# A hybrid decoder layer on eight cores: w_up streamed by row blocks, its last four blocks multiplied unsplit, and loads, the bias table and splits reordered

## The chip, the cores and the metric

The kernel runs on the 8 cores of one Trainium2 chip. Every core computes the output of its own 64 tokens and reads all weights itself; nothing is exchanged between cores. The metric is device time in microseconds (us) of the slowest core, as the median of several executions.

## The reference

One decoder layer, batch 1, 512 tokens, width 1024. Cut to what matters:

```
h   = rmsnorm(x, g_mix_pre);  u, q, k, v = split(h @ w_in)          # w_in 1024 x 2048
y_pool = rmsnorm(pool_mixer(u, w_pool, pool_scale), g_pool_out)     # trailing means over 2, 4, 8, 16 tokens
y_attn = rmsnorm(attention(q, k, v, rel_bias), g_attn_out)          # 8 heads of 64, T5 bias on the logits
x   = x + rmsnorm(concat(y_pool, y_attn) @ w_out, g_mix_post)       # w_out 1024 x 1024
h   = rmsnorm(x, g_mlp_pre)
ff  = square(relu(h @ w_up)) @ w_down                               # w_up 1024 x 4096, w_down 4096 x 1024
x   = x + rmsnorm(ff, g_mlp_post)
```

All in float32. The block-sparse selection takes every past key block here (two blocks of 256, top 3), so the attention is causal and dense.

## The kernel before

**Units of weights.** All weights come in units of 1 MB: 0 to 7 are w_in (128 rows of 2048 columns each), 8 to 11 w_out, 12 to 27 w_up, 28 to 43 w_down. SyncE's queue (SP) issues nearly all of their transfers in one fixed order. w_in and w_up pass through `raw`, a ring of five 1 MB slots, and are split there: ScalarE writes the rounded 16-bit high part (`in_hi`, `up_hi`, L439 and L445), VectorE the 16-bit rest (`in_lo`, `up_lo`, L604 and L612). A product then takes three 16-bit passes (high by high, high by rest, rest by high). w_out and w_down are not split: they land where they are used and are multiplied in float32. A raw slot is free for the unit five places later once VectorE has split what it holds; SP waits for that on the semaphore `unit_lo_done` (`through_raw`, L304).

**Slots.** The split halves live in 15 places of 1 MB: twelve slots of `split`, and, once their first contents are dead, the rest part of `hT`, the keys and the values (`FREED`, L49). `slot_free` (L223) says which earlier matmuls must be over before ScalarE may write a place.

**w_up before.** A unit is two row blocks of 128 rows by one quarter (1024 columns) of w_up, moved as two transfers of 512 KB. All 16 units are split, as 32 pairs of 1024-column instructions. `up(g)` (L975) multiplies one quarter at a time into one PSUM bank; then `relu_op` on ScalarE, `turn_hidden` on TensorE and `hidden_turned` on VectorE turn that quarter of the hidden values for `down` (L1002). The w_down transfers wait for `unit_used`, which counts w_up units multiplied, the last five for raw slots.

**Order of the work.** Each engine has a hand-written order. TensorE: turning and scaling x, then per row block of w_in the keys (L816), queries (L826) and u (L832); values (L849); scores (L857); the pooling mixer; probabilities turned (L863), values weighed (L876, after a first zero matmul L872); w_out (L903); `fill` (L789), matmuls without use that keep the engine busy while the norm is worked out; then up, down and the last norm. After row block 2 of w_in one matmul (L839) makes the 8 rows of the bias table along a diagonal and one (L793, `post_row`) spreads the gain row of the post norm.

**The bias table.** VectorE copies the 8 x 256 values (L671), GpSimd's queue writes them to DRAM (L397) as eight rows of 1 KB and then gathers from there, for each of 128 partitions, four runs of 192 values (L402) into `bias`; VectorE adds them to the scores (L628) and takes the maxima.

**Around it.** GpSimd's queue also loads x_own, pool_m and wp (L382 to L384). VectorE between 60 and 100 us alternates maxima, `normalize`, norms and `up_lo`; ScalarE alternates exponentials, copies out of PSUM and `up_hi`.

## Time and profile before

| | |
|---|---|
| median of 3 runs | 171.27 us (171.04 to 171.33) |
| the profiled execution's own time | 172.03 us |
| its span, slowest core (core 5) | 170.2 us |
| spans of cores 0 to 7 | 168.5, 166.6, 165.1, 167.5, 165.5, 170.2, 165.5, 168.1 us |
| busy, core 5 | TensorE 149.3 (88%), VectorE 83.8 (49%), ScalarE 81.8 (48%), GpSimd 20.4 us (12%) |
| moved by DMA, core 5 | 49.71 MB, mean 292 GB/s |

Busy time is the sum of an engine's instructions. TensorE is busy in nearly every slice until about 143 us and then waits between short bursts; VectorE and ScalarE are nearly idle from 122 us on. The rate of the transfers over the span is the view that tells where the last bytes are held up.

### The profile page before, as it was taken

The page shows a single profiled execution, that of the slowest core. Times are in us where ns is not written, and L with a number is a line of the kernel's source. Part 1 is how long each engine was busy: PE and PEld are TensorE (multiplying, and loading weights), DVE is VectorE, ACT ScalarE, POOL GpSimd, SP SyncE. Part 2 cuts the span into 40 slices and gives each one's busy share as a digit, 9 for nine tenths or more (in the row PEclk, how much of TensorE's full clock was granted, in tenths as well). Part 3 has the DMA queues.
Part 4 walks back from the last instruction along what each step waited for, and adds up shares of the span by engine and source line. Part 5 has one row for each costly group of instructions (what it writes and reads, how often), then busy time and mean ns, then how long its engine had stood idle before and what let it go on. Part 6 is the DMA issues. An engine that isn't in the chain of part 4 may idle for free.

```text
span 170.2 us, 2393 instructions; the slowest of 8 cores (165.1 to 170.2 us)
## 1 busy us (share of the span) xinstructions
PE 149.3 (88%) x915; PEld 71.1 (42%) x915; DVE 83.8 (49%) x114; ACT 81.8 (48%) x111; POOL 20.4 (12%) x48
## 2 busy tenths in 40 slices
PE   7896893999999999999999997999999998674850
PEld 2486331334444534452554584545553331111210
DVE  0034936779700329998689969799401100000011
ACT  3575909968007138879598648999311000000010
POOL 6448200020200003030000330100000000000010
PEclk9999998799999999999999999999999999999998
DMA  4999999999999999889999999999999999999702
GB/s 165 273 297 328 314 326 351 354 313 327 353 263 338 352 298 256 217 200 269 194 312 314 268 245 393 285 365 316 296 306 348 364 321 348 348 350 346 298 3 62
DMA packets 10594, 49.71 MB, mean 292 GB/s; under 512 B 1298, under 2 KB 1379, under 8 KB 7640
## 3 DMA queue, kind: packets, MB, share of 16 engines
q1 hardware_dynamic: 10060, 48.41, 89.5%
q0 software_dynamic: 384, 1.01, 2.2%
q10 hardware_dynamic: 140, 0.15, 0.3%
q8 instruction: 7, 0.11, 0.2%
q14 instruction: 3, 0.02, 0.1%
HBM read 49.29 MB, written 0.27 MB: 291 GB/s over the span
## 4 chain that ended last, share of the span: by engine, by line
PE 43%; issue 35%; DMA 11%; SPq 4%; DVE 2%; ACT 1%; POOL 1%; POOLq 0%; DVEq 0%; ACTq 0%
PE bank L849 12%; DMA raw<-in_w_in_dram 11%; PE bank L816 10%; PE bank L903 4%; PE bank L832 3%; PE bank L857 2%; PE bank L983 2%; PE bank L826 2%; PE bank L789 1%; PE bank L793 1%; POOL stat L408 1%; PE bank L863 1%; SPq L302 1%; PE bank L876 1%; SPq L321 1%
## 5 line engine op out<-in xcount | busy, mean ns | idle before, releaser
L617 DVE SCALAR_TENSOR_TENSOR split<-raw,stat,split 128x1024 f16<-128x1024 f32 x26 | 32.1, 1280 | 2.9 <-ACT split L452 2.9
L452 ACT ACTIVATE split<-raw,stat 128x1024 f16<-128x1024 f32 x26 | 28.1, 1142 | 0.0
L816 PE MATMUL bank<-hT,split 128*128 128x512 f16 x96 | 23.7, 400 | 4.9 <-DVE split L607 3.0
L607 DVE SCALAR_TENSOR_TENSOR split<-raw,stat,split 128x1024 f16<-128x1024 f32 (+1 forms) x17 | 19.7, 1215 | 6.2 <-ACT split L442 6.2
L442 ACT ACTIVATE split<-raw,stat 128x1024 f16<-128x1024 f32 (+1 forms) x17 | 17.8, 1092 | 9.7 <-DMA raw<-in_w_in_dram 9.6
L849 PE MATMUL bank<-split,hT 128*128 128x512 f16 x96 | 21.9, 379 | 0.0
L408 POOL TENSOR_TENSOR stat<-stat 128x1 f32<-128x1 f32 x6 | 7.2, 1202 | 115.2 <-DVE stat L641 115.2
L983 PE MATMUL bank<-split,bias 128*64 128x512 f16 x156 | 17.6, 380 | 0.8 <-DVE bias L748 0.8
L475 ACT ACTIVATE prob<-bank 128x512 f32<-128x512 f32 x1 | 0.6, 597 | 35.6 <-PE bank L1013 35.6
L816 PEld LDWEIGHTS bank<-hT,split 128*128 128x128 f16 x96 | 9.6, 102 | 18.0 <-issue 6.5
L763 DVE TENSOR_TENSOR mgg<-bank,rows 128x512 f32<-128x512 f32 x1 | 0.7, 692 | 32.2 <-ACT prob L475 32.2
L1013 PE MATMUL bank<-split,hT 128*64 128x512 f32 x72 | 16.1, 596 | 0.1
L849 PEld LDWEIGHTS bank<-split,hT 128*128 128x128 f16 x96 | 9.2, 98 | 11.0 <-issue 1.0
L1013 PE MATMUL bank<-raw,hT 128*64 128x512 f32 x40 | 9.5, 602 | 4.0 <-DMA raw<-in_w_down_dram 4.0
L983 PEld LDWEIGHTS bank<-split,bias 128*64 128x64 f16 x156 | 8.9, 110 | 8.3 <-issue 1.0
L1013 PEld LDWEIGHTS bank<-split,hT 128*64 128x64 f32 x72 | 4.9, 137 | 9.8 <-issue 8.6
L782 PE MATMUL bank<-x_own_s,x_tok 128*128 128x128 f32 x64 | 7.9, 279 | 1.0 <-DVE x_own_s L596 1.0
L782 PEld LDWEIGHTS bank<-x_own_s,x_tok 128*128 128x128 f32 x64 | 7.4, 192 | 1.7 <-issue 1.1
L623 DVE COPY hT<-bank 128x512 f32<-128x512 f32 x4 | 2.8, 691 | 9.8 <-PE bank L998 9.8
L903 PE MATMUL bank<-split,yT 128*64 128x512 f32 x32 | 7.5, 600 | 0.0
L1013 PEld LDWEIGHTS bank<-raw,hT 128*64 128x64 f32 x40 | 2.5, 136 | 11.0 <-DMA raw<-in_w_down_dram 8.4
L684 DVE COPY q_blocks<-bank 64x128 f32<-64x128 f32 x4 | 1.2, 288 | 11.8 <-PE bank L913 11.7
(130 smaller groups left out, 165.3 us busy)
## 6 DMA issues: line engine op xcount, KB each, us to landing
raw<-in_w_up_dram SPq DMA_DIRECT2D x32, 512.0 KB, 8.5
split<-in_w_down_dram SPq DMA_DIRECT2D x9, 1024.0 KB, 17.4
raw<-in_w_in_dram SPq DMA_DIRECT2D x8, 1024.0 KB, 13.6
split<-in_w_out_dram SPq DMA_DIRECT2D x4, 1024.0 KB, 18.7
raw<-in_w_down_dram SPq DMA_DIRECT2D x4, 1024.0 KB, 32.6
x_tok<-in_x_dram SPq DMA_DIRECT2D x4, 512.0 KB, 6.0
hT<-in_w_down_dram SPq DMA_DIRECT2D x1, 1024.0 KB, 26.0
x_tok<-in_w_down_dram SPq DMA_DIRECT2D x1, 1024.0 KB, 27.4
```

Of the source, the lines that this page charges most:

```text
L408: nc.gpsimd.tensor_tensor(r_row[:, i:i + 1], mean[:, i:i + 1], nhalf, ALU.pow).then_inc(r_ready, 1)
L442: nc.scalar.activation(in_pair(c, half, 0)[:, columns, :], in_raw(c, half)[:, columns, :], ACT.Copy, scale=g_ws[:, c:c + 1]).then_inc(unit ...
L452: nc.scalar.activation(slot(split_slot(u))[:, 0, part], raw_slot(u)[:, part], ACT.Copy, scale=g_up_ws[:, c:c + 1]).then_inc(unit_hi, 2)
L607: nc.vector.scalar_tensor_tensor(out=in_pair(c, half, 1)[:, columns, :], in0=in_raw(c, half)[:, columns, :], scalar=g_ws[:, c:c + 1], in1= ...
L617: nc.vector.scalar_tensor_tensor(out=to[:, 1, part], in0=raw_slot(u)[:, part], scalar=g_up_ws[:, c:c + 1], in1=to[:, 0, part], op0=ALU.mul ...
L782: ins = nc.tensor.matmul(x_bank(t, half)[:, c % 4, :], x_tok[:, t, c * P:(c + 1) * P], diag_r[:, t, :], start=True, stop=True)
L816: ins = nc.tensor.matmul(score_bank(p)[:], in_chunk(S_K, w, c)[:, p * P:(p + 1) * P], hT[:, a, c, :], start=c == 0 and n == 0, stop=c == K ...
L832: ins = nc.tensor.matmul(u_bank[0:REACH, :], hT[:, a, c, SEQ - REACH:], in_chunk(S_U, w, c), start=c == 0 and n == 0, stop=c == KC - 1 and ...
L849: ins = nc.tensor.matmul(v_bank(t)[:], hT[:, a, c, t * P:(t + 1) * P], in_chunk(S_V, w, c), start=c == 0 and n == 0, stop=c == KC - 1 and ...
L903: ins = nc.tensor.matmul(to[h * TOK:(h + 1) * TOK, :], yT[:, c, :], slot_f32(S_OUT + c // 2)[:, place:place + HALF], start=c % NG == 0, st ...
L983: ins = nc.tensor.matmul(bank[4 + g][h * TOK:(h + 1) * TOK, :], h2T[:, c, a, :], slot(split_slot(u))[:, w, place:place + HALF], start=c == ...
L1013: ins = nc.tensor.matmul(ff_bank[h * TOK:(h + 1) * TOK, :], aT[:, c, :], direct_place(u)[:, place:place + HALF], start=c == 0, stop=u == U ...
```

## The change

- **w_up.** A unit becomes one row block by one half (2048 columns), moved by one transfer of 1 MB. Units 12 to 19 are the eight row blocks of the first half, 20 to 27 those of the second. Units 12 to 23 go through `raw` and are split, mostly by one instruction of 2048 columns per engine (units 12, 13, 20, 21 and, on ScalarE alone, 19 in two). Units 24 to 27 are not split: they land in places of their own and are multiplied in float32 with a float32 copy of the hidden input (`h2T_f32`), two new VectorE instructions.
- **Places.** `direct(u)` gives place and condition of units 24 to 43: 24 takes the raw slot of 19 once that is split, 25 the values' place after the weighing, 26, 29, 30 and 31 further raw slots, 27 and 28 two w_out slots after w_out is used, 32 to 43 the slots of w_up units in the order of use.
- **MLP order.** Both banks of a half are filled together: up(0), four blocks of up(1), two turns, the four unsplit blocks, two w_down units, two turns, the rest of w_down.
- **Loads.** w_in blocks 0 to 3 are issued before the small tables. x_own, pool_m and wp move from GpSimd's queue to SP's, behind w_in block 7.
- **Bias table.** Two small matmuls behind row block 3 give it with positions on partitions; the copy (L671) moves behind the first half of w_in block 5's `in_lo` calls. Two transfers write it to DRAM in runs of 4 values (16 bytes); the gather then reads one run of 768 values (3 KB) per partition, and L628 reads `bias` with a step of 4 values.
- **Orders.** Two `input_hi`/`input_lo` pairs of x move ahead of the first `in_hi`/`in_lo`. On ScalarE and VectorE the splits of units 12 to 21 are placed anew among exponentials, maxima and normalizations. The second `post_row` moves from before w_out's last half to behind the first fill; the fills shrink from 10 and 10 to 8 and 5.

The diff, cut to its core:

```diff
-U_OUT, U_UP, U_DOWN, UNITS = 8, 12, 28, 44
+U_OUT, U_UP, U_DIRECT, U_DOWN, UNITS = 8, 12, 24, 28, 44
...
-        bias = sb("bias", [P, NPAIR, NEAR])
+        bias = sb("bias", [P, NEAR, NPAIR])
...
-                g, c0 = (u - U_UP) // 4, 2 * ((u - U_UP) % 4)
-                return w_up[0].rearrange("(c p) n -> p c n", p=P)[:, c0:c0 + 2, g * D:(g + 1) * D]
+                c, n0 = (u - U_UP) % KC, (u - U_UP) // KC * 2 * D
+                return w_up[0].rearrange("(c p) n -> c p n", p=P)[c, :, n0:n0 + 2 * D]
...
+        def direct(u):
+            places = {24: (raw_slot(19), raw_free(19)), 25: (slot_f32(V_SLOT), (pv_mm, 1)),
+                      26: (raw_slot(20), raw_free(20)), 27: (slot_f32(10), (mix_mm, 1)),
+                      28: (slot_f32(11), (mix_mm, 1)), 29: (raw_slot(21), raw_free(21)),
+                      30: (raw_slot(22), raw_free(22)), 31: (raw_slot(23), raw_free(23))}
+            return places[u] if u in places else (slot_f32(FREED[u - 32]), (unit_used, u - 31))
...
             def through_raw(u):
-                for half in range(2):
-                    sp.wait_ge(unit_lo_done, 4 * (nth(u) - RAW) + (2 * half + 2 if nth(u) - RAW >= KC else 4))
-                    sp.dma_start(raw_slot(u)[:, half * D:(half + 1) * D], unit_source(u)[:, half, :]).then_inc(
-                        raw_in[nth(u) % RAW][half], 16)
+                sp.wait_ge(unit_lo_done, 4 * (nth(u) - RAW) + 4)
+                sp.dma_start(raw_slot(u), unit_source(u)).then_inc(raw_in[nth(u) % RAW], 16)
...
-            rows_of_w_in(0)
+            for c in range(4):
+                rows_of_w_in(c)
...
-            for c in range(1, KC):
+            for c in range(4, KC):
                 rows_of_w_in(c)
+            for h in range(2):
+                sp.dma_start(x_own[h * TOK:(h + 1) * TOK, :], x_own_in[:, h * HALF:(h + 1) * HALF]).then_inc(own_in, 16)
+            sp.dma_start(pool_m[:].rearrange("p g n -> p (g n)"), pool_matrix).then_inc(pool_in, 16)
+            sp.dma_start(wp[:], w_pool[0].rearrange("g c n -> c g n")).then_inc(pool_in, 16)
...
-            for u in range(U_DOWN, UNITS):
-                d = u - U_DOWN
-                if d < 11:
-                    sp.wait_ge(unit_used, d + 2)
+            for u in range(U_DIRECT, UNITS):
+                place, free = direct(u)
+                sp.wait_ge(*free)
...
-            pool.dma_start(rows_dram, diag_row).then_inc(rows_out, 16)
+            for b in range(2):
+                pool.dma_start(bass.AP(rows_dram.tensor, b * P * NPAIR, [[NPAIR, P], [SPAN * NPAIR, 2], [1, NPAIR]]),
+                               diag_heads[:, b * NHEAD:(b + 1) * NHEAD].rearrange("p (h a) -> p h a", h=2)).then_inc(
+                    rows_out, 16)
...
-                               bass.AP(rows_dram.tensor, h * SPAN,
-                                       [[1, TOK], [2 * SPAN, NPAIR], [1, NEAR]])).then_inc(bias_in, 16)
+                               bass.AP(rows_dram.tensor, h * SPAN * NPAIR,
+                                       [[NPAIR, TOK], [NPAIR, NEAR], [1, NPAIR]])).then_inc(bias_in, 16)
...
+            for pair in range(2):
+                nc.vector.tensor_tensor(h2T_f32[:, 2 * pair:2 * pair + 2, :], h2_last(pair),
+                                        g_up_ws[:, NG + 2 * pair:NG + 2 * pair + 2].unsqueeze(2).broadcast_to([P, 2, TOK]),
+                                        ALU.mult).then_inc(h2_direct, 1)
...
-            post_row(R_MLP_POST, bank[2])
             pe.wait_ge(yT_attn, 1)
...
-            fill(10)
+            fill(8)
             both_halves(M_MIX, 1)
-            fill(10)
+            post_row(R_MLP_POST, bank[2])
+            fill(5)
...
-            def up(g):
+            def up(half, chunks=range(KC)):
...
+                    else:
+                        pe.wait_ge(h2_direct, 1 + c % 4 // 2)
+                        pe.wait_ge(direct_in[u - U_DIRECT], 16)
+                        for i in range(2):
+                            for h in range(2):
+                                place = i * D + h * HALF
+                                ins = nc.tensor.matmul(bank[4 + 2 * half + i][h * TOK:(h + 1) * TOK, :],
+                                                       h2T_f32[:, c - NG, :], direct(u)[0][:, place:place + HALF],
+                                                       start=False, stop=c == KC - 1)
...
             up(0)
-            up(1)
+            up(1, range(0, 4))
             turn_hidden(0)
-            up(2)
             turn_hidden(1)
-            up(3)
+            up(1, range(4, KC))
+            pe.wait_ge(row_ready, NROW)
+            for u in range(U_DOWN, U_DOWN + 2):
+                down(u)
             turn_hidden(2)
```

VectorE's order of the splits before and after, with the work between them:

```
before: max0 norm 12a max1 y_pool nrm0 max2 12b nrm1 max3 13 14 s_own 15a nrm2,3 15b 16 17 18 19a | yT | 19b 20a 20b 21a | mix
after:  max0 norm 12a max1 12b y_pool nrm0 13a nrm1 13b 14 max2,3 15 nrm2,3 16 s_own 17 18        | yT | 19 20a 20b     | mix
```

On ScalarE, `up_hi(17)` as a whole now stands before the copies of the last turned probabilities (L472), where before its first half stood there.

## Rows read from the trace of the kernel before

**Rows 1.** The cores: span and mean granted TensorE clock.
```profile
core 5: 170.2 us, clock 0.986
```

**Rows 2.** Ten-us windows of core 5: length, engines' busy us, PEclk, DMA share, GB/s.
```profile
60.00:70.00 10.00, 10.00 (x40) 4.26 (x39) 7.07 (x15) 7.01 (x11) 1.54 (x1) 1.00 0.99 268
70.00:80.00 10.00, 10.00 (x65) 4.66 (x63) 9.12 (x17) 8.36 (x13) 1.52 (x1) 1.00 0.89 211
80.00:90.00 10.00, 10.00 (x81) 5.35 (x78) 7.85 (x7) 7.93 (x10) 0.00 (x0) 1.00 1.00 275
90.00:100.00 10.00, 9.93 (x96) 6.01 (x95) 8.92 (x12) 7.82 (x10) 1.72 (x2) 1.00 0.98 256
140.00:150.00 10.00, 7.71 (x35) 1.88 (x30) 0.00 (x0) 0.00 (x0) 0.00 (x0) 1.00 1.00 344
150.00:160.00 10.00, 6.07 (x26) 1.45 (x24) 0.00 (x0) 0.00 (x0) 0.00 (x0) 1.00 0.98 366
```

**Rows 3.** The same columns, three shorter windows of core 5.
```profile
92.50:95.00 2.50, 2.50 (x25) 1.09 (x26) 2.50 (x4) 2.50 (x4) 0.10 (x1) 1.00 0.96 265
95.00:97.50 2.50, 2.50 (x15) 1.02 (x12) 2.50 (x3) 1.60 (x2) 1.43 (x1) 1.00 1.10 274
97.50:100.00 2.50, 2.50 (x25) 2.50 (x24) 1.51 (x4) 1.76 (x3) 0.20 (x1) 1.00 0.81 151
```

**Rows 4.** The chain of waits on core 5: start us, us, what.
```profile
7.30 18.33 DMA raw<-in_w_in_dram
...
28.40 4.44 PE bank L816 x12
...
35.63 2.70 PE bank L816 x12
...
76.90 3.58 PE bank L903 x16
...
86.65 0.23 PE bank L872 x2
...
96.98 2.43 PE bank L789 x20
...
103.83 2.78 PE bank L983 x24
```

**Rows 5.** Waits of SyncE's queue: us in total, times, longest.
```profile
SPq L307 <- DVE split L617: 41.6, 20, 12.3
```

**Rows 6.** Groups by line and form: count, busy us, mean ns.
```profile
L617 DVE SCALAR_TENSOR_TENSOR split<-raw,stat,split 128x1024 f16<-128x1024 f32 x26 | 32.1, 1280 | 2.9 <-ACT split L452 2.9
...
L607 DVE SCALAR_TENSOR_TENSOR split<-raw,stat,split 128x512 f16<-128x512 f32 x2 | 1.5, 747 | 2.2 <-ACT split L442 2.2
```

**Rows 7.** The timeline of core 5 between 60 and 94 us: start, us, engine, line.
```profile
62.72 0.37 DVE L628 TENSOR_TENSOR bank<-bank,bias 128x192 f32<-128x192 f32 x1 [3.38 <-PE bank L858]
...
68.37 1.28 DVE L617 SCALAR_TENSOR_TENSOR split<-raw,stat,split 128x1024 f16<-128x1024 f32 x1
...
84.76 1.07 ACT L472 ACTIVATE x_tok<-bank 128x512 f32<-128x512 f32 x2
...
92.28 2.48 DVE L617 SCALAR_TENSOR_TENSOR split<-raw,stat,split 128x1024 f16<-128x1024 f32 x2
```

**Rows 8.** DMA issues: count, KB each, median us from issue to landing.
```profile
bias<-diag_rows_dram POOLq DMA_DIRECT2D x2, 192.0 KB, 8.7
x_own<-in_x_own_dram POOLq DMA_DIRECT2D x2, 128.0 KB, 8.3
wp<-in_w_pool_dram POOLq DMA_DIRECT2D x1, 256.0 KB, 12.5
...
diag_rows_dram<-mgg POOLq DMA_DIRECT2D x1, 8.0 KB, 6.7
```

**Rows 9.** GpSimd's queue on the timeline of core 5.
```profile
35.32 0.53 POOL L397 DMA_DIRECT2D diag_rows_dram<-mgg  x1 [16.98 <-DVE mgg L671]
...
42.30 1.25 POOL L402 DMA_DIRECT2D bias<-diag_rows_dram  x2 [5.89 <-DMA diag_rows_dram<-mgg]
```

More of the change, by code:

```diff
@@ L50 @@
 FREED = (4, 5, 2, 3, 0, 1, 8, 9, 6, 7, HT_SLOT, K_SLOT, V_SLOT, 10, 11)
-UP_SLOT = tuple(FREED[i % len(FREED)] for i in range(N_UP))
 TURNS = ((0, 0), (0, 1), (1, 0), (1, 1), (2, 0), (3, 0), (2, 1), (3, 1))
@@ L443, in in_hi, with up_hi @@
                                      scale=g_ws[:, c:c + 1]).then_inc(unit_hi, columns.stop - columns.start)
-            def up_hi(u, *halves):
-                for half in halves:
-                    if half == 0:
-                        act.wait_ge(*slot_free(u))
-                    raw_landed(u, half)
-                    c = 2 * ((u - U_UP) % 4) + half
-                    part = slice(half * D, (half + 1) * D)
-                    nc.scalar.activation(slot(split_slot(u))[:, 0, part], raw_slot(u)[:, part], ACT.Copy,
-                                         scale=g_up_ws[:, c:c + 1]).then_inc(unit_hi, 2)
+            def up_hi(u, first=0, last=2):
+                if first == 0:
+                    act.wait_ge(*slot_free(u))
+                    raw_landed(u)
+                c = (u - U_UP) % KC
+                part = slice(first * D, last * D)
+                nc.scalar.activation(slot(split_slot(u))[:, 0, part], raw_slot(u)[:, part], ACT.Copy,
+                                     scale=g_up_ws[:, c:c + 1]).then_inc(unit_hi, 2 * (last - first))
             def keys(p):
@@ L549, in _ @@
             square(1, mix[:], junk[:, 0:HALF], 1 / D ** 0.5)
-            up_hi(22, 0)
+            up_hi(21, 1, 2)
+            up_hi(22)
             for pair in range(2):
@@ L569, in relu_op @@
                 nc.scalar.activation(hidden[g % 2], hidden[g % 2], ACT.Square).then_inc(sq_done, 1)
-            relu_op(0)
-            up_hi(25, 0, 1)
-            up_hi(26, 0, 1)
             act.wait_ge(row_mm, 2)
             nc.scalar.activation(rows[:, R_MLP_POST, :], bank[2][:], ACT.Copy).then_inc(row_ready, 1)
-            up_hi(27, 0, 1)
-            for g in range(1, NGROUP):
+            for g in range(NGROUP):
                 relu_op(g)
@@ L610, in in_lo, with up_lo @@
                                                op1=ALU.subtract).then_inc(unit_lo_done, n - columns.start)
[L612 to L619 removed]
+            def up_lo(u, first=0, last=2):
+                dve.wait_ge(unit_hi, 4 * nth(u) + 2 * last)
+                c = (u - U_UP) % KC
+                part, to = slice(first * D, last * D), slot(split_slot(u))
+                nc.vector.scalar_tensor_tensor(out=to[:, 1, part], in0=raw_slot(u)[:, part],
+                                               scalar=g_up_ws[:, c:c + 1], in1=to[:, 0, part], op0=ALU.mult,
+                                               op1=ALU.subtract).then_inc(unit_lo_done, 2 * (last - first))
             def hidden_turned(g):
@@ L838, in _ @@
                     pe.wait_ge(table_in, 48)
-                    nc.tensor.matmul(bank[0][0:NHEAD, 0:SPAN], rel_tab, onehot, start=True, stop=True).then_inc(diag_mm, 1)
+                    for b in range(2):
+                        table = nc.tensor.matmul(bank[0][:, b * NHEAD:(b + 1) * NHEAD], onehot[:, b * P:(b + 1) * P], rel_tab,
+                                                 start=True, stop=True)
+                    table.then_inc(diag_mm, 1)
                     pe.wait_ge(post_in, 32)
```

192 lines of the change are left out of this document (89 added, 103 removed).

## The prediction

> **What bounds the kernel now.** I read the ten-us windows of the slowest core first. From 60 to 100 us TensorE is busy throughout; from 140 to 160 us it is busy 7.71 and 6.07 of 10 us, so it idles 2.3 + 3.9 = 6.2 us, while the transfers run at 344 and 366 GB/s [rows 2]. The end is thus set by the last bytes of w_down. Why are they late? Between 60 and 100 us the same windows show 268, 211, 275 and 256 GB/s. Against 344 this is (76 + 133 + 69 + 88) x 10 / 344 = 10.6 us of transfer time lost [rows 2]. SyncE's queue says where: it waits 41.6 us, in 20 waits, for splits of w_up on VectorE [rows 5]. The ring of five raw slots is full, and a transfer starts only when a split ends. The shorter windows show the last part: 265, 274 and 151 GB/s from 92.5 to 100 us, a loss of (79 + 70 + 193) x 2.5 / 344 = 2.5 us [rows 3]. So there are two candidates for the end: the bytes (first now) and TensorE (6.2 us behind). I work out both.
>
> **TensorE up to the MLP**, which starts at 103.83 us [rows 4].
> - Row block 2 of w_in lands at 7.30 + 18.33 = 25.6 us, and TensorE starts on it at 28.40 [rows 4]. Two loads of 128 KB and one of 256 KB [rows 8], and one of 80 KB by the program, come through GpSimd's queue before that and now come behind all of w_in. 0.6 MB at 344 GB/s is 1.7 us. Bounds: 0, if the landing is not held up by them, and 3.4, because the twelve matmuls after this wait took 4.44 us where the next block's took 2.70 [rows 4], which would be saved too if TensorE no longer cooled. I take 1.7. On SP the four loads cost issue time only, with w_in blocks 4 to 7 queued ahead; their first readers come after 55 us.
> - The small tables behind w_in block 3, the x splits moved ahead of the first w_in split, and the two small matmuls for the bias table: the first two only bring TensorE sooner to the wait on row block 2, which covers them; the third is a few tenths either way. All at 0.
> - `up_hi(17)` as one piece now precedes the copies of turned probabilities. Those ended at 84.76 + 1.07 = 85.83 us [rows 7], TensorE needed them at 86.65 [rows 4]: 0.8 us of room. 1024 more columns cost about 2 x (1280 - 747) ns = 1.1 us on VectorE [rows 6], and I take the same on ScalarE. This costs 0.3 us (0 to 0.6).
> - Splits of 2048 columns instead of two of 1024 cost 1280 + 1066 = 2.35 us instead of 2.56 [rows 6]. Between the attention output and the w_out result VectorE has four of 1024 (5.1 us) before, one of 2048 and two of 1024 (4.9) after. VectorE and not TensorE ends last there, so this gives 0.2 us and the `post_row` that leaves TensorE at that place gives nothing.
> - The first fill takes 2.43 us for 20 records [rows 4]; 8 instead of 10 take 1.95, and the norm's sum comes 0.5 us sooner. The second, shorter fill with the `post_row` in it lies beside the chain GpSimd-VectorE that releases x1s. 0.
>
> Sum: -1.7 + 0.3 - 0.2 - 0.5 = **-2.1 us** for the start of the MLP.
>
> **TensorE in the MLP.** A split product of 64 columns by 512 takes 2.78 / 24 = 0.116 us a pass; 16 records of float32 (8 matmuls) take 3.58 us, 0.447 us each [rows 4]. Units 24 to 27 have 16 such products: 16 x 0.447 = 7.2 us instead of 48 x 0.116 = 5.6. That is **+1.6 us**. Nothing else changes in number. The turns are covered: two or four units of other work lie between a relu and its turn. The splits that go (8 pairs, 8 x 1.28 us on VectorE [rows 6]) were beside TensorE's work. If only TensorE counted, the end would move by -2.1 + 1.6 - 6.2 = **-6.7 us**.
>
> **The bytes.** Their number stays; what counts is when the queue stops running dry.
> - Unit 24 waits for the split of unit 19. Before, its second half ended at 92.28 + 1.24 = 93.5 us [rows 7]. After, VectorE passes the attention output 1.7 - 0.3 = 1.4 us sooner, at 90.9, and splits 19 as one piece by 93.2. That gate moves 0.3 us. Unit 12 moves more: its second half ended at 68.37 + 1.28 = 69.65, 6.9 us after the first bias addition at 62.72 [rows 7]; now two maxima, a norm step and two splits come to 4.9 us, 2.1 sooner, or 3.8 with the shift. So the ring gains between 0.3 and 3.8 us of transfer. The last gate decides most of what has landed, so I take a value near the low end, 1.2.
> - From unit 24 on the queue no longer follows the splits one by one: 25 needs only the weighed values, 26 unit 20's split some 2.6 us later, 27 and 28 the w_out product. Five units are about 15 us of transfer at 344 GB/s, enough over the norm to units 29 to 31 (splits of 21 to 23), and units 32 and up need w_up units that TensorE uses in 1.4 us each where a transfer takes 3. SP's queue is in order: 25 to 28 wait behind 24, and everything behind 29. So the loss of 2.5 us [rows 3] closes.
>
> Sum: **-3.7 us**. This is less than TensorE's 6.7, so the bytes still end last. The profiled execution took 172.03 us (span 170.2 [rows 1] and 1.8 around it), 0.76 above the median of the runs. 172.03 - 3.7 = 168.3, and on the median's scale **167.6 us**. The own range of this case goes from -1.5 (half of the last loss closes) to -6.3 (2.5 + 3.8): 169.8 to 165.0.
>
> **Rivals.**
> 1. *TensorE becomes the bound.* If the earlier splits close most of the 10.6 us [rows 2], the end moves by the 6.7 us above: 164.6. For it: the whole loss is large. Against: the gate of unit 19 hardly moves.
> 2. *The bias table comes late: slower.* Before, the write is issued at 35.32 and takes 6.7 us, the gather is issued by 43 and takes 8.7 [rows 8, 9]; the table is there at about 52, and the first addition needs it at 62.72 [rows 7]: 11 us of room. After, the copy waits for row block 3 and half of block 5, so the write is issued near 39 (3.7 later), and the need is 1.7 sooner: 5.6 us of room. The write now has 512 runs of 16 bytes. The nearest rows are the old write of 8 runs (6.7 us) and the old gather of 512 runs (8.7 us) [rows 8]. I take 8.7, as it has the same number of runs; the bound above is twice that, 17.4, and the gather, with 128 long runs, at most its old time. At 8.7 there are 3.6 us left. At 17.4 the table is 5.1 us late; maxima, exponentials and every split queue behind it on VectorE, so the result is -3.7 + 5.1 = +1.4, 172.7 us. It turns the sign from a write of 16 us on. The Trainium skill (DMA: Bandwidth & Descriptors, Specifications) says that a transfer wants pieces of at least 512 bytes, below which the engine reads, modifies and writes. By that rule the write lies at the long end and the result is that of this rival; no row here has a 16-byte piece, and the gather's 768-byte pieces don't test it.
> 3. *Nothing moves.* If 211 to 275 GB/s is what eight cores get from the memory at that time, the last byte keeps its time: 171.3. Against it: all cores stream later too and this one gets 344 [rows 2], and the waits of [rows 5].
>
> L628 with a step of 4 values: taken at its 0.37 us [rows 7]; if doubled, four times 0.37 on VectorE, 1.5 us, inside the range.
>
> **From cases to numbers.** Forecast 0.60; rival 1 0.18; a smaller gain (170 to 170.9) 0.04; rival 3 0.06; rival 2 0.12. About 0.2% (0.34 us) is what the measurement can tell from no change. Faster 0.82, same 0.06, slower 0.12. The range from 164.0 to 171.0 leaves out rival 2, the tail of rival 1 and half of rival 3.
>
> **What would show it.** Right: the windows between 90 and 110 us at 330 GB/s and above, SP waiting for fewer splits, the wait before row block 2 of w_in shorter, L1013 records of 0.6 us in the new w_up line, and TensorE still waiting for w_down transfers at the end, by some 3 us in all. The MLP starts near 101.7 on a core like this one. Wrong: L628 released by a DMA (rival 2); no DMA wait at the end (rival 1); the same rates at 70 to 100 us with SP not waiting (rival 3). The step I trust least is the 1.2 us of the ring.

## The result and the profile after

The changed kernel takes 168.69 us (median of 4 runs, 167.91 to 169.23) where before takes 171.3 in the same comparison: the ratio is 0.9862, 95% interval [0.9828, 0.9896]. That is 1.4% faster, 2.4 us, where 3.7 were forecast. The profiled execution took 168.78 us, and its slowest core, core 0, spans 167.0 us against 170.2 of core 5 [rows 1].

Two things are needed to read the numbers below. The time is that of the slowest of eight cores, so I also give a core mean: the mean span of all cores of all executions whose mean granted clock was 0.965 or more. It is 167.7 us before and 165.2 after. And some cores, in the last group of four experiments (6, 9, 10 and 12) many or all of them, were granted only 0.81 of the full TensorE clock from about 108 us on, in runs of before too, so there only cores at the same clock are compared.

The windows of core 0 of the changed kernel, with the columns of [rows 2, 3]:

```profile
38.00:40.00 2.00, 2.00 (x11) 0.90 (x10) 1.25 (x2) 1.95 (x2) 0.00 (x0) 1.00 1.45 308
40.00:42.00 2.00, 2.00 (x15) 0.87 (x13) 1.49 (x2) 0.00 (x0) 0.00 (x0) 1.00 0.77 68
42.00:44.00 2.00, 2.00 (x11) 0.82 (x9) 0.00 (x0) 0.00 (x0) 0.00 (x0) 1.00 0.79 199
44.00:46.00 2.00, 2.00 (x15) 0.94 (x14) 0.00 (x0) 0.00 (x0) 0.00 (x0) 1.00 0.94 234
46.00:48.00 2.00, 2.00 (x10) 0.75 (x8) 0.00 (x0) 1.73 (x3) 0.29 (x1) 1.00 0.95 281
60.00:70.00 10.00, 8.45 (x49) 3.69 (x48) 6.57 (x11) 7.10 (x10) 0.00 (x0) 1.00 1.00 342
70.00:80.00 10.00, 9.85 (x40) 4.03 (x41) 9.86 (x14) 8.21 (x11) 0.55 (x1) 0.83 1.00 327
80.00:90.00 10.00, 9.84 (x104) 5.73 (x102) 6.97 (x6) 7.65 (x8) 0.00 (x0) 1.00 0.90 293
92.50:95.00 2.50, 2.50 (x13) 0.66 (x9) 2.50 (x4) 1.25 (x2) 1.52 (x1) 1.00 0.91 295
95.00:97.50 2.50, 2.50 (x19) 2.34 (x20) 1.96 (x5) 1.52 (x3) 0.09 (x1) 1.00 0.92 279
97.50:100.00 2.50, 2.02 (x13) 1.22 (x11) 2.02 (x4) 2.13 (x2) 1.44 (x1) 1.00 1.10 315
100.00:110.00 10.00, 9.29 (x82) 4.94 (x84) 6.86 (x10) 3.64 (x6) 1.53 (x1) 1.00 0.98 301
```

Read the last column. From 60 to 90 us the transfers now run at 342, 327 and 293 GB/s where they ran at 268, 211 and 275 [rows 2], and 97.5 to 100 us is 315 in place of 151 [rows 3]. From 90 to 110 us, where I had named 330 GB/s and above as the sign of being right, core 0 has 314 and 301, and the eight cores 308 to 337. And there is a new hole: 68 GB/s from 40 to 42 us and 199 behind it, where core 5 had 331 and 371 before. Against 344 the five windows from 38 to 48 us lose (36 + 276 + 145 + 110 + 63) x 2 / 344 = 3.7 us.

What lies ahead of that hole is GpSimd's write of the bias table (timeline of GpSimd, core 0):

```profile
33.75 1.68 POOL L404 DMA_DIRECT2D diag_rows_dram<-mgg  x2 [17.77 <-DVE mgg L676]
35.47 0.52 POOL L407 MEMSET q_blocks<- 128x512 f32 x1
47.71 1.07 POOL L411 DMA_DIRECT2D bias<-diag_rows_dram  x2 [11.72 <-DMA diag_rows_dram<-mgg]
```

Two transfers of 4 KB (512 runs of 16 bytes in all) are issued from 33.75 us on, and GpSimd waits 11.72 us before it can issue the gather. The waits of the same core:

```profile
SPq L314 <- DVE split L619: 39.6, 7, 19.5
...
PE bank L1039 <- DMA split<-in_w_down_dram: 4.2, 4, 1.7
...
DVE bank L630 <- DMA bias<-diag_rows_dram: 3.4, 1, 3.4
```

SyncE still waits 39.6 us for splits, now in 7 waits in place of 20 [rows 5]: the sum says little, since a queue that runs ahead of its ring waits as well. The second says that TensorE still waits for w_down at the end (5.0 us with 0.8 for one more place; some 3 were forecast). The third looks like the sign of rival 2: VectorE waited 3.4 us for the bias table, and on core 5 4.9 us, and these were the slowest cores of this execution (167.0 and 166.5 us; the others 164.0 to 166.2). But the other six cores wait 3.4 us at the same place for the scores (L873), and all eight did so before (L858). The first addition starts at 57.25 us on core 0, between the 56.35 and 58.43 of those six, and at 59.51 on core 5. So the table was last by next to nothing on core 0 and by 1.5 us on core 5. What comes next on core 0 is a longer wait:

```profile
57.25 0.49 DVE L630 TENSOR_TENSOR bank<-bank,bias 128x192 f32<-128x192 f32 x1 [3.41 <-DMA bias<-diag_rows_dram]
...
62.04 1.15 ACT L461 ACTIVATE split<-raw,stat 128x1024 f16<-128x1024 f32 x1 [5.87 <-DMA raw<-in_w_up_dram]
...
63.29 1.28 DVE L619 SCALAR_TENSOR_TENSOR split<-raw,stat,split 128x1024 f16<-128x1024 f32 x1 [4.76 <-ACT split L461]
```

VectorE is free again at 58.5 us and then idles 4.76 us, because ScalarE waits 5.87 us for unit 12, the first unit of w_up. All eight cores show this (VectorE idles 3.0 to 4.8 us, ScalarE 4.1 to 5.9), so the table's lateness is hidden on both of its cores, and what is late is a load.

The chain of waits on core 0:

```profile
24.74 2.59 PE bank L828 x12
...
35.45 26.48 DMA raw<-in_w_up_dram
...
101.35 2.78 PE bank L1001 x24
```

TensorE goes from row block to row block without the wait before block 2, which starts at 24.74 in place of 28.40 [rows 4], and the MLP starts at 101.35 in place of 103.83. These are the slowest cores of each execution; the mean of the eight MLP starts moves only from 100.4 to 100.0. The load of w_up issued at 35.45, unit 12, is in the chain for 26.48 us.

### The profile page after: what moved, and what is told of

Same layout as the page of the kernel before. It is cut to its first block, busy times and chain, and to the rows that moved or that the text cites. A ratio compares the mean times of both kernels' runs of the same rounds, so it can differ in the third digit from the quotient of the medians.

```text
span 167.0 us, 2241 instructions; the slowest of 8 cores (164.0 to 167.0 us)
## 1 busy us (share of the span) xinstructions
PE 149.4 (89%) x887; PEld 69.5 (42%) x887; DVE 74.1 (44%) x100; ACT 72.2 (43%) x96; POOL 17.7 (11%) x45
## 4 chain that ended last, share of the span: by engine, by line
issue 37%; DMA 26%; PE 21%; DVE 8%; ACT 4%; POOL 2%; POOLq 0%; SPq 0%; ACTq 0%; DVEq 0%
DMA raw<-in_w_up_dram 22%; PE bank L828 6%; DVE split L619 4%; DMA x_tok<-in_x_dram 4%; PE bank L794 2%; PE bank L844 2%; POOL stat L417 2%; PE bank L1001 2%; PE bank L864 2%; PE bank L918 2%; ACT split L461 2%; PE bank L801 1%; PE bank L838 1%; DVE split L610 1%; ACT prob L438 1%
## 5 line engine op out<-in xcount | busy, mean ns | idle before, releaser
L619 DVE SCALAR_TENSOR_TENSOR split<-raw,stat,split 128x1024 f16<-128x1024 f32 (+1 forms) x14 | 24.1, 1737 | 6.8 <-ACT split L461 6.8
L1039 PE MATMUL bank<-split,hT 128*64 128x512 f32 x88 | 20.1, 597 | 4.2 <-DMA split<-in_w_down_dram 4.2
L461 ACT ACTIVATE split<-raw,stat 128x1024 f16<-128x1024 f32 (+1 forms) x15 | 21.0, 1426 | 5.9 <-DMA raw<-in_w_up_dram 5.9
L864 PE MATMUL bank<-split,hT 128*128 128x512 f16 x96 | 23.0, 393 | 0.0
L828 PE MATMUL bank<-hT,split 128*128 128x512 f16 x96 | 22.0, 379 | 0.4 <-DVE split L610 0.4
L610 DVE SCALAR_TENSOR_TENSOR split<-raw,stat,split 128x1024 f16<-128x1024 f32 (+1 forms) x17 | 19.9, 1217 | 2.1 <-ACT split L451 2.1
L451 ACT ACTIVATE split<-raw,stat 128x1024 f16<-128x1024 f32 (+1 forms) x17 | 17.7, 1089 | 4.6 <-DMA raw<-in_w_in_dram 4.6
L1001 PE MATMUL bank<-split,bias 128*64 128x512 f16 x120 | 13.3, 380 | 0.7 <-DVE bias L755 0.7
L1039 PEld LDWEIGHTS bank<-split,hT 128*64 128x64 f32 x88 | 6.0, 137 | 18.0 <-issue 10.3
L574 ACT ACTIVATE prob<-bank,stat 128x512 f32<-128x512 f32 x4 | 2.7, 680 | 19.0 <-PE bank L1010 10.8
L1001 PEld LDWEIGHTS bank<-split,bias 128*64 128x64 f16 x120 | 6.6, 110 | 6.7 <-DVE bias L755 1.0
L788 PE MATMUL bank<-hT 128*128 128x512 f16 x16 | 5.7, 519 | 1.5 <-DVE hT L646 1.3
L844 PE MATMUL bank<-split,hT 128*80 128x512 f16 x24 | 6.7, 389 | 0.0
## 6 DMA issues: line engine op xcount, KB each, us to landing
x_tok<-in_w_up_dram SPq DMA_DIRECT2D x1, 1024.0 KB, 10.3
```

The source lines that it names most:

```text
L451: nc.scalar.activation(in_pair(c, half, 0)[:, columns, :], in_raw(c, half)[:, columns, :], ACT.Copy, scale=g_ws[:, c:c + 1]).then_inc(unit ...
L461: nc.scalar.activation(slot(split_slot(u))[:, 0, part], raw_slot(u)[:, part], ACT.Copy, scale=g_up_ws[:, c:c + 1]).then_inc(unit_hi, 2 * ( ...
L610: nc.vector.scalar_tensor_tensor(out=in_pair(c, half, 1)[:, columns, :], in0=in_raw(c, half)[:, columns, :], scalar=g_ws[:, c:c + 1], in1= ...
L619: nc.vector.scalar_tensor_tensor(out=to[:, 1, part], in0=raw_slot(u)[:, part], scalar=g_up_ws[:, c:c + 1], in1=to[:, 0, part], op0=ALU.mul ...
L828: ins = nc.tensor.matmul(score_bank(p)[:], in_chunk(S_K, w, c)[:, p * P:(p + 1) * P], hT[:, a, c, :], start=c == 0 and n == 0, stop=c == K ...
L844: ins = nc.tensor.matmul(u_bank[0:REACH, :], hT[:, a, c, SEQ - REACH:], in_chunk(S_U, w, c), start=c == 0 and n == 0, stop=c == KC - 1 and ...
```

## The experiments

### 1. The table in its old form and place (kernel e1_old_table)

The changed kernel, with this undone:

```diff
-bias = sb("bias", [P, NEAR, NPAIR])
+bias = sb("bias", [P, NPAIR, NEAR])
...
-for b in range(2):
-    pool.dma_start(bass.AP(rows_dram.tensor, b * P * NPAIR, [[NPAIR, P], [SPAN * NPAIR, 2], [1, NPAIR]]), ...)
+pool.dma_start(rows_dram, diag_row).then_inc(rows_out, 16)
...
-if c == 3:
+if c == 2:
```

with the copy of the table, on VectorE, ahead of the splits of w_in's row block 4 again.

> The changed kernel with the bias table made, written (8 rows of 1 KB) and placed as before. Theory A (the 512 writes of 16 bytes hold up all transfers: after them the changed kernel moved 68, 199 and 234 GB/s in three windows of 2 us where 344 is usual, 3.2 us of transfer): 165.0 to 166.3 us, 2.4 to 3.7 below the changed kernel, and no window under 270 GB/s between 38 and 48 us. Theory B (the end is set elsewhere, and what is lost at 40 us is made up while the ring is full): within 0.5 us of the changed kernel, 168.2 to 169.2.

Measured: 166.84 us, ratio to before 0.9729 [0.9685, 0.9773]; the core mean is 164.1. Against the changed kernel's 0.9862 that is 1.3%, 2.3 us (with these intervals between about 1.3 and 3.2); by the core means it is 1.1 us. The windows of core 1, its slowest (164.7 us):

```profile
40.00:42.00 2.00, 2.00 (x15) 0.89 (x13) 1.42 (x2) 0.00 (x0) 0.00 (x0) 1.00 1.04 366
42.00:44.00 2.00, 2.00 (x11) 0.91 (x10) 0.00 (x0) 0.00 (x0) 0.00 (x0) 1.00 1.00 236
44.00:46.00 2.00, 2.00 (x15) 0.86 (x13) 0.00 (x0) 0.00 (x0) 0.00 (x0) 1.00 1.01 256
```

The hole at 40 us is gone and no core waits for the table. The direction is theory A's, but the time lies 0.5 us above its range, and two windows lie under the 270 GB/s that it named (236 and 256). The change holds a part that costs 2.3 us, and without it the kernel is 2.7% faster than before (2.1% by the core means). How it costs shows at the place of the three rows above, here on core 0 of this kernel:

```profile
57.43 1.15 ACT L458 ACTIVATE split<-raw,stat 128x1024 f16<-128x1024 f32 x1 [1.00 <-DMA raw<-in_w_up_dram]
57.50 0.36 DVE L627 TENSOR_TENSOR bank<-bank,bias 128x192 f32<-128x192 f32 x1 [3.40 <-PE bank L861]
...
58.68 1.28 DVE L616 SCALAR_TENSOR_TENSOR split<-raw,stat,split 128x1024 f16<-128x1024 f32 x1
```

The bias addition starts when it did in the changed kernel, but unit 12 is there: ScalarE starts on it at 57.4 to 58.5 us on the eight cores, in the changed kernel at 60.4 to 62.9. SyncE issues its transfer at 34.5 and 35.5 us on core 0, so 3.6 of the 4.6 us are the transfer's own. VectorE's split of it stands ahead of the second maximum, so the attention waits with it: the MLP starts at 97.3 to 98.9 us here (mean 98.1) and at 98.6 to 101.3 (mean 100.0) in the changed kernel.

### 2. The old form at the new place (kernel e2_old_form)

The diff of experiment 1 without its last part (the table's matmul stays at row block 3, the copy behind block 5's first split).

> As e1_old_table, but the table is still made behind row block 3 and copied behind half of block 5. If the form of the write is what costs and the later place nothing (the table had some 5 us of room): within 0.4 us of e1_old_table. If the place costs: 0.5 to 1.5 us above it, with L628's like waiting for the gather on the slowest core.

Measured: 167.7 us, 0.9746 [0.9697, 0.9795], core mean 164.1. The median lies 0.9 us above experiment 1's, where a cost of the place was expected, but the ratio only 0.2%, inside both intervals, the core means are equal, and no core waits for the gather. The place costs nothing that this can tell; the form is what costs.

### 3. A write of 16-byte runs that nobody waits for (kernel e3_spare_write)

Experiment 1's kernel, and, once the table's own write has landed and ahead of the gather:

```diff
+for b in range(2):
+    pool.dma_start(bass.AP(spare_dram.tensor, b * P * NPAIR, [[NPAIR, P], [SPAN * NPAIR, 2], [1, NPAIR]]),
+                   reverse[:, b * NHEAD:(b + 1) * NHEAD].rearrange("p (h a) -> p h a", h=2)).then_inc(spare_out, 16)
```

> e1_old_table plus one more write of 512 runs of 16 bytes, of constants, into DRAM that nothing reads; nothing waits for it but the end of GpSimd's queue. If the cost of the table is the transfers that such writes hold up: back to within 0.7 us of the changed kernel, 168.0 to 169.2, with windows near 70 to 200 GB/s behind the write. If the cost was that the table came late (on two cores the first bias addition waited 3.4 and 4.9 us): as e1_old_table, within 0.5 us.

Measured: 170.33 us, 0.99 [0.9861, 0.9939], core mean 166.7: 1.7% or 2.9 us slower than experiment 1 (2.6 by the core means), 1.1 us above the range given for this case. Windows of core 5:

```profile
44.00:46.00 2.00, 2.00 (x14) 0.88 (x13) 0.00 (x0) 0.00 (x0) 0.00 (x0) 1.00 0.31 19
46.00:48.00 2.00, 2.00 (x11) 0.89 (x10) 0.00 (x0) 1.05 (x2) 0.00 (x0) 1.00 0.62 77
```

8 KB in runs of 16 bytes, read by nobody, bring the whole core down to 19 and 77 GB/s for 4 us. On all eight cores the first bias addition waits 3.4 us for the scores and not for the table, and unit 12 is late again (VectorE starts its split at 62.3 to 63.8 us; 58.7 to 59.7 in experiment 1). So the cost needs no reader that is late: the write itself holds up the weights that SyncE's queue is bringing. The Trainium skill says that transfers from every issuing engine run on the same 16 DMA engines and interleave (DMA: Bandwidth & Descriptors, Issuing engines are not separate DMA queues), and that a piece under 512 bytes is read, modified and written (same page, Specifications). The trace agrees with the first: GpSimd's write slows SyncE's loads. No run here shows the second, nor why a run of 16 bytes takes this long; number and size of the runs were not varied one by one. The number alone is not enough in a read: the gather of before has 512 runs too, of 768 bytes, and behind its issue at 42.30 us [rows 9] core 5 has 371, 336 and 278 GB/s in three windows of two us.

### 4. The new table alone, in the kernel before (kernel e5_before_new_table)

The diff of experiment 1 without its last part, turned round and put into the kernel before.

> The kernel before with one thing of the change, the relative-bias table in the new format (table written in two transfers whose runs are 16 bytes, bias read with head pairs innermost, bias add with a step of 4 elements), at its old place in the order of work. Theory A (the 16-byte writes hold up every transfer of the core, and the transfers bound this kernel too): the windows behind the two writes fall under 200 GB/s for 4 to 6 us and the kernel is 2 to 3.5 us slower than before, 173.3 to 174.8 where before is 171.3. Rival B (the write cost time only in the changed kernel, since there the units of w_up wait as wholes of 1 MB behind it): 171.3 to 171.9. Rival C (the bias add with a step is what cost, 4 x 0.14 us): 171.6 to 172.2, with no dip in the windows.

Measured: 174.8 us, 1.0194 [1.0145, 1.0243], core mean 171.5 against 167.6. The table in its new form costs the old kernel 3.3 us (3.9 by the core means), at the upper edge of theory A's range; rivals B and C are out. No core waits for the table here. Windows of core 2:

```profile
38.00:40.00 2.00, 2.00 (x15) 0.94 (x10) 1.42 (x2) 1.51 (x2) 0.00 (x0) 1.00 1.78 102
40.00:42.00 2.00, 2.00 (x15) 0.79 (x13) 1.06 (x1) 0.00 (x0) 0.00 (x0) 1.00 0.38 27
```

### 5. All of w_up split again, in whole units (kernel e4_all_split)

The changed kernel, new table kept:

```diff
-U_OUT, U_UP, U_DIRECT, U_DOWN, UNITS = 8, 12, 24, 28, 44
+U_OUT, U_UP, U_DIRECT, U_DOWN, UNITS = 8, 12, 28, 28, 44
...
-up_lo(23)
+for u in range(23, 28):
+    up_lo(u)
```

with the slots of w_up and w_down cycling as before the change.

> The changed kernel with the last four w_up units split like the others (through the raw ring, places as before the change). Theory A (the queue must not follow the splits from unit 24 on): 1.5 to 3 us slower than the changed kernel, 170.2 to 171.7, and the low windows near 92 to 100 us come back. Theory B (TensorE matters more: float32 costs it 1.6 us): 0.5 to 1.6 us faster than the changed kernel.

Measured: 175.77 us, 1.0232 [1.018, 1.0285], core mean 172.5. That is 3.7%, 6.3 us, slower than the changed kernel (7.3 by the core means), more than any of the theories gave. Windows of core 5:

```profile
100.00:105.00 5.00, 3.81 (x32) 1.94 (x31) 2.06 (x4) 4.18 (x7) 0.00 (x0) 1.00 0.37 152
105.00:110.00 5.00, 5.00 (x48) 2.71 (x49) 4.80 (x5) 3.59 (x3) 1.53 (x1) 1.00 0.40 113
```

The queue runs dry, but from 100 to 110 us, when all transfers up to the last split units have run ahead and the next must wait for the norm and the splits behind it. SyncE's queue on core 5 shows it, the first w_down unit in this kernel and then in the changed one:

```profile
109.22 6.78 SPq L351 DMA_DIRECT2D split<-in_w_down_dram  x9
```

```profile
95.83 0.48 SPq L348 DMA_DIRECT2D split<-in_w_down_dram  x1
```

I had blamed the grain of 1 MB for part of it, which the next kernel tests.

### 6. All split, in halves, with the old table (kernel e10_split_halves)

```diff
-sp.wait_ge(unit_lo_done, 4 * (nth(u) - RAW) + 4)
-sp.dma_start(raw_slot(u), unit_source(u)).then_inc(raw_in[nth(u) % RAW], 16)
+for half in range(2):
+    sp.wait_ge(unit_lo_done, 4 * (nth(u) - RAW) + (2 * half + 2 if nth(u) - RAW >= KC else 4))
+    sp.dma_start(raw_slot(u)[:, half * D:(half + 1) * D],
+                 unit_source(u)[:, half * D:(half + 1) * D]).then_inc(raw_in[nth(u) % RAW][half], 16)
```

and ScalarE's and VectorE's split operations one half at a time.

> The changed kernel with the old table, w_up's last quarter split as before, and all units of w_up loaded, split and let go in halves of 512 KB. The fourth experiment (all split, new table, whole units) took 175.8 where the changed kernel took 168.7. Theory A (the direct units themselves are worth the 5 us, since the last four units need neither split nor a slot of the ring): less the table's 2 to 3.4 us it comes to 172.4 to 173.8. Rival B (it was the whole-unit gate of 1 MB that made the fourth experiment slow, and the direct units are worth only the 1.5 to 3 us expected of them): 168.3 to 170.0. Rival C (both by halves): 170.0 to 172.4.

Measured: 175.46 us, 1.0191 [1.015, 1.0232]. Its 38 cores at full clock have a mean of 170.7 us, against 164.1 in experiment 1, so 6.6 us. Rivals B and C are out; the direction is theory A's and the size lies beyond it (it had 172.4 to 173.8). The windows of core 3, then of the same core of experiment 1:

```profile
60.00:100.00 40.00, 37.89 (x272) 19.13 (x272) 32.74 (x49) 31.71 (x45) 4.07 (x4) 1.00 0.99 317
100.00:105.00 5.00, 5.00 (x48) 2.59 (x45) 3.30 (x4) 5.00 (x5) 1.54 (x1) 1.00 0.26 84
105.00:110.00 5.00, 5.00 (x50) 2.61 (x46) 5.00 (x6) 1.05 (x3) 0.00 (x0) 1.00 0.96 147
```

```profile
60.00:100.00 40.00, 38.07 (x279) 19.53 (x280) 32.30 (x43) 31.68 (x39) 3.59 (x3) 1.00 0.95 317
100.00:110.00 10.00, 10.00 (x94) 5.25 (x92) 6.41 (x7) 1.69 (x4) 1.53 (x1) 1.00 1.00 325
```

Both kernels have 317 GB/s from 60 to 100 us. Most of the difference is what follows: 84 and 147 GB/s against 325, (260 + 197) x 5 / 344 = 6.6 us on this core, against 0.6. The hole is as deep as with whole units, so the grain is not what makes it. Of the 6.6 us between the core means about 1.0 belongs to the halves (experiment 7), which leaves 5.6; with whole units it was 7.3. Splitting w_up earlier takes the loss out of 60 to 100 us, and without the direct units it comes back at 100 to 110. Experiments 5 and 6 undo two things at once: units 24 to 27 are split again, and the places that `direct(u)` gives to 24 to 31, seven of which need no w_up unit to be multiplied first, go too. Which of the two keeps the queue running was not separated. (The order of the last splits in these kernels is mine, so 5.6 to 7.3 us is the worth of the direct units with their places against this order.)

### 7. Transfers of 512 KB alone (kernel e7_halves)

Experiment 1's kernel with the diff of experiment 6 on SyncE; the split operations stay as they are.

> The changed kernel with the old table (166.8) and with each split unit of w_up loaded in two transfers of 512 KB, each with its own semaphore, and each let go by its own half of the slot, as before the change. It tells what the 1 MB grain costs or brings (rows of 8 KB against rows of 4 KB for one partition). Theory A (whole slots are let go 1.5 to 3 us later than half slots, and the ring of five runs dry at 80 to 100 us): windows 80 to 100 us rise from 293 and about 290 GB/s to over 320, and the kernel is 0.5 to 1.5 us faster, 165.3 to 166.3. Rival B (the dips come from VectorE and ScalarE being late with the splits, whichever the grain): 166.6 to 167.1. Rival C (smaller transfers cost their fixed time on the queue and SP has twice the waits): 167.3 to 168.0.

Measured: 168.75 us, 0.9822 [0.9771, 0.9874], core mean 165.1. Beside the others of its group (167.18 and 167.03, core means 164.3 and 164.0) this is about 0.9% or 1.0 us slower, though the intervals of the ratios overlap. Theory A is out: smaller transfers don't lift the window 80 to 90 us over 320 (305 on core 1). The direction is rival C's, and the time lies 0.8 us above its range.

### 8. The three loads back on GpSimd's queue (kernel e6_pool_loads)

```diff
-sp.dma_start(x_own[...]), sp.dma_start(pool_m[...]), sp.dma_start(wp[...])
+pool.dma_start(x_own[...]), pool.dma_start(pool_m[...]), pool.dma_start(wp[...])
```

> The changed kernel with the old table (as in the first experiment, 166.8) and with the loads of x_own, pool_m and wp back on GpSimd's queue behind the last of the r_x, as before the change. Theory A (moved off the GpSimd queue they let w_in block 2 land sooner, the term of -1.7 us of the prediction, and the end is set by the bytes, so that the MLP's earlier start is worth only what the bytes leave of it): the wait of TensorE for DMA w_in before row block 2 comes back (some 4 us, block 2 starting 2.5 to 4 us later), and the end is 0.3 to 1.7 us later, 167.1 to 168.5. Rival B (the whole start is hidden under the bytes, which are the same in sum): 166.6 to 167.0. Rival C (full worth on the path, with the attention's start later by as much): 168.5 or more.

Measured: 167.18 us, 0.9741 [0.9698, 0.9784], core mean 164.3 against 164.1. The time lies at the lower edge of theory A's range, but its sign is missing: the wait before row block 2 did not come back, TensorE waits 0.4 to 1.3 us for splits there on the eight cores. The MLP starts 0.8 us later in the mean (98.1 to 99.9). No effect on the end that can be told from none.

### 9. The front alone, in the kernel before (kernel e9_front_alone)

```diff
-rows_of_w_in(0)
+for c in range(4):
+    rows_of_w_in(c)
```

and the three loads behind w_in on SyncE's queue.

> The kernel before with the front of the change alone: the first four transfers of w_in are issued ahead of the table's loads, and x_own, pool_m and wp go through SP's queue behind w_in in place of GpSimd's. Theory A (the prediction's: the slowest core's wait for w_in block 2, 4.4 us, falls away, and the end follows it by 1 to 1.7 us): the cores' MLP starts, 99.4 to 103.8 us before, draw together under 100.5, and the kernel is 169.6 to 170.4. Rival B (the wait was one core's in one execution, 0 to 1.3 us on most others, and the bytes set the end): 171.0 to 171.5, no change that can be measured. Rival C (full worth on the path): 167.5 to 169.3.

Measured: ratio 1.0029 [0.9994, 1.0065], and at the same clock (0.92) a core mean of 169.4 us against 169.1. The eight MLP starts are 98.2 to 99.3 us where they were 99.4 to 103.8 (at the full clock, on another chip), no core waits before row block 2, and the end does not move. Rival B.

### 10. The whole front as before, in the changed kernel (kernel e12_front_as_before)

Experiments 8 and 9 turned round together, on experiment 1's kernel, with the first low part of w_in ahead of two of the input's again.

> The changed kernel with the old table (166.8) and its whole front as before the change: one transfer of w_in, the table's loads, then w_in's others; x_own, pool_m and wp on GpSimd's queue; the first low part of w_in ahead of two of the input's. Theory A (the front is worth 1 to 1.7 us at the end by the slowest core): the MLP starts of the cores spread again, the latest at 101 us or more where it was 98.9, and the kernel is 167.8 to 168.6. Rival B (the bytes set the end, the front is hidden): 166.6 to 167.2 whatever the starts. Rival C (all of the wait comes back at the end): 169 or more.

Measured: 170.39 us, with the lower clock on cores of every execution, so that it can't be held against the ranges. The 22 cores at full clock have a mean of 164.8 us against 164.1 in experiment 1; the MLP starts at 98.2 to 99.7 against 97.3 to 98.9, so theory A's late starts (101 and more) are missing. The front is worth about 0.7 us here, between theories A and B.

### 11. The fill and the post row as before (kernel e8_fills)

```diff
-fill(8)
+fill(10)
 both_halves(M_MIX, 1)
-post_row(R_MLP_POST, bank[2])
-fill(5)
+fill(10)
```

> The changed kernel with the old table (166.8) and with 20 filling matmuls and the MLP's post row ahead of the mix, as before the change, in place of 13 and the post row behind the mix. Theory A (the predicted term of -0.5 us: the fill lies on TensorE's chain ahead of the MLP, but the MLP's end is set by the bytes): the MLP starts 0.3 to 0.6 us later and the end moves by 0 to 0.3 us, 166.7 to 167.2. Rival B (the chain is TensorE's to the end): 167.2 to 167.5. Rival C (less fill leaves the granted clock lower at the start of the MLP, so that more fill is faster): under 166.5 with a PE clock at 95 to 105 us above that of the first experiment.

Measured: 167.03 us, 0.9722 [0.9677, 0.9767], core mean 164.0. The MLP starts at 97.5 to 99.2 us against 97.3 to 98.9. That is 0.2 us later in the mean, and nothing at the end, as theory A allowed.

### 12. Unit 17 split in a hole of ScalarE (kernel e11_hole)

```diff
-values(2)
 up_hi(17)
+values(2)
```

> The changed kernel with the old table (166.8) and the first part of unit 17's split moved one step up on ScalarE, ahead of the copy of the third values, for which ScalarE stood idle 2.0 us at 76.4 us (the wait for the third values) while unit 17 lay landed. Theory A (the ring of five slots is what keeps the transfers at 293 GB/s at 80 to 90 us, and unit 17's slot is let go 2 us sooner): that window rises over 315 GB/s, and the kernel is 0.5 to 1.5 us faster, 165.3 to 166.3. Rival B (later waits take its place: unit 18's slot, and the end stays): 166.6 to 167.0. Rival C (the values and the turned probabilities come later, and TensorE's attention with them): 167.3 or more, with the MLP's start later than 98.4 us.

Measured: 169.32 us, 0.9836 [0.9799, 0.9872], again with the lower clock on some cores, so that neither number can be held against experiment 1's. Windows of core 3, at full clock, in experiment 1 and here, and then of core 7, which had the lower clock in this execution (163.5 and 167.7 us):

```profile
80.00:90.00 10.00, 9.26 (x111) 4.79 (x111) 8.32 (x6) 8.91 (x11) 0.76 (x1) 1.00 0.85 297
```

```profile
80.00:90.00 10.00, 9.35 (x111) 4.78 (x111) 6.66 (x6) 7.03 (x8) 0.93 (x1) 1.00 0.99 317
```

```profile
120.00:130.00 10.00, 10.00 (x40) 2.98 (x36) 0.00 (x0) 2.53 (x4) 0.00 (x0) 0.81 0.99 346
```

The window of 80 to 90 us rises as theory A said: from 271 to 297 GB/s on seven cores and 329 on one to 317 to 333 on all eight. So ScalarE's hole was what delayed that slot. The end gains little: a core mean of 163.8 (28 cores) against 164.1, rival B within the noise. Whether it beats experiment 1 stays open.

## Why the prediction was right, and where not

The direction and the bound held: the bytes ended last before and after (TensorE still waits 5.0 us for w_down on core 0), and the time is inside the range. The sum was 3.7 us where 2.4 came, and that it came so close is in part luck: the ring was priced too small and the bias table not at all, and the two errors work in opposite directions. A ledger on core 3 shows both: transfer time lost against 344 GB/s, (344 - rate) x length / 344, from windows of five kernels.

| core 3 | before | after | exp. 1 | exp. 4 | exp. 6 |
|---|---|---|---|---|---|
| 36 to 60 us | 1.5 | 5.0 | 1.3 | 5.6 | 2.5 |
| 60 to 100 us | 6.0 | 1.4 | 3.1 | 5.5 | 3.1 |
| 100 to 150 us | 1.5 | 0.1 | 0.7 | 0.6 | 7.8 |
| sum | 9.0 | 6.5 | 5.1 | 11.7 | 13.4 |
| span | 167.5 | 164.0 | 163.9 | 170.5 | 171.8 |

The rows of before and after that it comes from:

```profile
36.00:60.00 24.00, 24.00 (x127) 11.14 (x125) 9.81 (x15) 10.44 (x16) 1.26 (x2) 1.00 1.01 322
60.00:100.00 40.00, 38.62 (x282) 20.93 (x283) 34.97 (x51) 30.55 (x44) 6.11 (x4) 1.00 1.00 292
100.00:150.00 50.00, 45.93 (x306) 19.55 (x303) 17.54 (x19) 17.22 (x22) 0.55 (x1) 1.00 1.00 334
```

```profile
36.00:60.00 24.00, 24.00 (x128) 11.30 (x127) 8.66 (x13) 6.91 (x12) 2.07 (x5) 1.00 0.99 273
60.00:100.00 40.00, 37.74 (x267) 19.30 (x268) 33.56 (x43) 31.64 (x41) 3.96 (x4) 1.00 1.00 332
100.00:150.00 50.00, 48.00 (x297) 19.51 (x292) 8.98 (x11) 7.39 (x10) 1.53 (x1) 1.00 0.99 343
```

Sums and spans move together on this core: sums differ from before by -2.5, -3.9, +2.7 and +4.4 us, spans by -3.5, -3.6, +3.0 and +4.3. Over cores 0 to 3, at full clock in all five, the mean sums differ by -1.5, -3.1, +3.2 and +3.3 us and the mean spans by -1.5, -2.7, +5.0 and +4.1. So the bytes account for most of it, except in experiment 4, where 1.8 of the 5.0 us lie outside these windows.

- **The ring** (1.2, "the step I trust least") was too small. On the profiled core 0 the loss from 60 to 100 us fell from 10.6 to (2 + 17 + 51 + 30) x 10 / 344 = 2.9 us (314 GB/s from 90 to 100), so 7.7 gained where 3.7 was forecast for ring and last loss together. The gates went as worked out: unit 19's split ended at 92.8 us (93.2 forecast). But I took the last gate as deciding "most of what has landed", and the slots before it were let go earlier by more (unit 12's second half ended at 66.9 in place of 69.65). The 10.6 was also the slowest core's: the eight cores lost 6.4 in the mean and lose 1.8 now, so 4.6 were gained.
- **The direct units** were rightly named as what keeps the queue from running dry, and between 92.5 and 100 us the loss fell from 2.5 to (49 + 65 + 29) x 2.5 / 344 = 1.0 us. Their worth was mis-sized, since I looked for it only where the loss stood before. Without them and their places the loss moves behind 100 us (experiments 5, 6) and 5.6 to 7.3 us are lost.
- **The bias table** is the term that the sum lacked. Rival 2 gave the write 8.7 us, bounded it by 17.4, and priced it as lateness alone. It was issued at 33.75 us where 39 was worked out, its two transfers took 10.3 us in the median, and GpSimd waited 11.7. The table was late by 1.5 us on one core and by next to nothing on another, and hidden there; so rival 2's sign, L628 released by a DMA, came, and its mechanism cost nothing. What cost is a step that the prediction did not have: while the write runs, nearly nothing else gets through, and the first unit of w_up, with the attention behind it, comes late on every core. Experiment 3 has that without any late reader (2.9 us), experiment 4 with the old kernel (3.3 us), experiment 1 with the changed one (2.3 us; by the core means 2.6, 3.9 and 1.1). In the changed kernel some is given back later: core 3 loses 3.7 us more than experiment 1 at 36 to 60 us and 2.3 less behind it.
- **The start of the MLP** moved by 2.5 us from slowest core to slowest core (2.1 forecast), which is a second piece of luck: the mean of eight moved by 0.4, and by 2.4 in experiment 1, without the table. The largest term behind it fell. I gave -1.7 to loads that leave GpSimd's queue; experiment 8 puts them back and nothing happens at the end. The 4.4 us block [rows 4] was one core's in one execution: the wait for the split of that block was 3.0 us on core 5 and 0 to 0.9 on the others. For the end the front is worth 0 (experiment 9) to 0.7 us (experiment 10), as the bytes hide it; the sum did go by the bytes, so this cost it little.
- **TensorE in the MLP.** Four direct units took 118.6 to 125.5 us, 6.9 against 7.2 forecast. Right.
- **The fill** (-0.5) is lost under the bytes (experiment 11).
- **The bias addition with a step of 4** was taken at 0.37 and bounded by double. The groups by form, after and then experiment 1, show 0.15 us more each:

```profile
L630 DVE TENSOR_TENSOR bank<-bank,bias 128x192 f32<-128x192 f32 x4 | 2.0, 508 | 3.4 <-DMA bias<-diag_rows_dram 3.4
```

```profile
L627 DVE TENSOR_TENSOR bank<-bank,bias 128x192 f32<-128x192 f32 x4 | 1.4, 360 | 3.4 <-PE bank L861 3.4
```

Rival 1 (TensorE becomes the bound, 164.6) did not occur at full clock. Rival 3 is excluded by the windows. The best form here is that of experiment 1, 166.84 us, the change without its table; experiments 2, 8 and 11 can't be told from it.

## What to carry to other kernels

Where the bytes set the end, ask of each small DMA not only when it lands but what it does to the large ones: 8 KB in runs of 16 bytes cost 2.3 to 3.3 us of the slowest core's time. Judge a wait on the slowest core against the other cores before pricing it, since a wait of one core in one execution is no term of the sum, and a wait that all cores have, of the same length, is not the doing of the releaser that one of them names. When a stage stops starving a queue, look for where it will starve next: a gain at 60 to 100 us came back as a loss at 100 to 110 until units without a split, in places that were free early, filled the gap.
